# Queries and keys come out of their products turned, odd heads pair with their neighbours, and four smaller changes

**Trace summary.** One profiled execution on the slowest core, in us unless ns is written; L12 is line 12 of the kernel. 1 busy time (PEld: TensorE's weight loads), 2 busy tenths in 40 slices (PEclk: granted clock), 3 DMA queues, 4 the chain that ended last, 5 costly groups with the idle time before them and its releaser, 6 DMA issues.

```text
span 2528.9 us, 33457 instructions
## 1 busy us (share of the span) xinstructions
PE 2430.2 (96%) x14725; PEld 1310.8 (52%) x14725; DVE 482.4 (19%) x1208; ACT 399.0 (16%) x967; POOL 108.8 (4%) x186
## 2 busy tenths in 40 slices
PE   7999999999999989999999998999999999999997
PEld 3578675487776454776756754333333333333332
DVE  3241002232001441200021523011101110101012
ACT  1330000151000141200011621111101111110111
POOL 3210100000000020100000200000000000000000
PEclk9899999979999999999997998999999999999999
DMA  9547723614434263344424233999999999999994
GB/s 293 194 44 155 273 91 130 220 47 168 142 132 146 94 226 117 108 153 139 146 83 168 76 141 135 369 390 371 357 368 392 336 377 383 379 349 369 391 372 158
DMA packets 244388, 567.89 MB, mean 225 GB/s; under 512 B 10224, under 2 KB 21680, under 8 KB 244240
## 3 DMA queue, kind: packets, MB, share of 16 engines
q1 hardware_dynamic: 232352, 532.24, 57.5%
q0 software_dynamic: 11888, 33.46, 6.1%
HBM read 556.49 MB, written 9.18 MB: 224 GB/s over the span
## 4 chain that ended last, share of the span: by engine, by line
PE 93%; ACT 3%; DVE 2%; issue 1%; DMA 0%; DVEq 0%; POOL 0%; SPq 0%; ACTq 0%
PE ps_d L1300 15%; PE ps_a L900 13%; PE ps_x L1327 8%; PE ps_s L1300 8%; PE ps_a L1092 7%; PE ps_d L1092 7%; PE ps_x L1109 4%; PE ps_s L1109 4%; PE ps_x L1333 4%; PE ps_x L1007 3%; PE ps_s L942 3%; PE ps_x L942 3%; PE ps_a L1076 2%; PE ps_a L989 2%; PE ps_d L1076 2%; PE ps_s L1284 1%
## 5 line engine op out<-in xcount | busy, mean ns | idle before, releaser
L900 PE MATMUL ps_a<-slots,hT 128*128 128x512 f32 (+4 forms) x672 | 282.7, 579 | 17.6 <-ACT hT L1543 9.8
L1327 PE MATMUL ps_x<-slots,PT 128*32 128x512 f32 x1792 | 212.9, 592 | 0.8 <-ACT PT L1714 0.8
L900 PEld LDWEIGHTS ps_a<-slots,hT 128*128 128x128 f32 x672 | 129.0, 199 | 162.9 <-issue 148.0
L1300 PE MATMUL ps_d<-slots,hT 128*32 128x512 f32 x1792 | 195.8, 593 | 0.6 <-ACT hT L1664 0.6
L1300 PE MATMUL ps_d<-slots,N 128*32 128x512 f32 x1792 | 196.0, 593 | 0.0
L1092 PE MATMUL ps_a<-hT,slots 128*128 128x256 f32 x864 | 192.7, 381 | 3.1 <-issue 3.1
L1092 PE MATMUL ps_d<-hT,slots 128*128 128x256 f32 x864 | 190.9, 379 | 0.0
L1092 PEld LDWEIGHTS ps_a<-hT,slots 128*128 128x128 f32 x864 | 165.0, 191 | 31.2 <-issue 9.1
L1092 PEld LDWEIGHTS ps_d<-hT,slots 128*128 128x128 f32 x864 | 164.2, 190 | 22.3
L2407 DVE TENSOR_TENSOR proj<-proj,ps_d 128x512 f32<-128x512 f32 x33 | 22.7, 688 | 598.3 <-PE ps_d L1092 524.3
L1327 PEld LDWEIGHTS ps_x<-slots,PT 128*32 128x32 f32 x1792 | 58.1, 110 | 133.0 <-issue 133.0
(11 more groups left out here) (349 smaller groups left out, 2310.1 us busy)
## 6 DMA issues: line engine op xcount, KB each, us to landing
slots<-in_moe_w_gate SPq DMA_DIRECT2D x56, 2048.0 KB, 9.5
slots<-in_moe_w_up SPq DMA_DIRECT2D x56, 2048.0 KB, 10.9
slots<-in_moe_w_down SPq DMA_DIRECT2D x56, 2048.0 KB, 11.3
slots<-in_ffn_w_gate_up SPq DMA_DIRECT2D x20, 2048.0 KB, 9.9
slots<-in_ffn_w_down SPq DMA_DIRECT2D x10, 2048.0 KB, 8.5
slots<-in_w_in SPq DMA_DIRECT2D x8, 2048.0 KB, 8.6
slots<-in_ff_w_gate SPq DMA_DIRECT2D x5, 2048.0 KB, 8.1
slots<-in_ff_w_up SPq DMA_DIRECT2D x5, 2048.0 KB, 7.8
```

The source lines that it names most:

```text
L900: last = pe.matmul(b[:, 0:c], lhs[:, k, t * P:(t + 1) * P], v[:, k, :], start=(k == 0), stop=(k == s["k"] - 1))
L1300: last = pe.matmul(b[TILE * j:TILE * j + TILE, :], x_of[i][:, k, TILE * c:TILE * c + TILE], views[w][:, k, :], start=(k == 0), stop=(k == ...
L1327: last = pe.matmul(b0[TILE * j:TILE * j + TILE, :], mine(f + o, c), v[:, f + o, 512 * half:512 * half + 512], start=(first and o == 0), st ...
```

**Old kernel.**

| | us |
|---|---|
| median of three runs | 2506.47 |
| the profiled execution | 2530.67 |
| its span | 2528.9 |
| TensorE (PE) busy | 2430.2 (96%) |
| VectorE busy | 482.4 (19%) |
| ScalarE busy | 399.0 (16%) |
| chain that ended last, share on PE | 93% |
| mean granted TensorE clock | 0.973 |

**Task.**

```python
def cross_attention(x, mem, w_q, w_k, w_v, w_o):
    ...
    lg = jnp.einsum('bshd,bmhd->bhsm', q, k).astype(jnp.float32) * X_HEAD_DIM ** -0.5
    p = jax.nn.softmax(lg, axis=-1).astype(v.dtype)
    o = jnp.einsum('bhsm,bmhd->bshd', p, v).reshape(B, S, X_HEADS * X_HEAD_DIM)
    return o @ w_o

def odd_mixer(x, w_in, pe_k, w1_k, w2_k, pe_v, w1_v, w2_v, w_out, rel_table):
    q, kc, vc, ks, vs, kw, vw, gl = split_cols(x @ w_in, ODD_WIDTHS)
    ...
    lg = jnp.einsum('bsghd,bngd->bghsn', qg, kc).astype(jnp.float32) * scale + bias_c
    p_cmp = jax.nn.softmax(jnp.where(valid_c, lg, NEG_INF), axis=-1) * valid_c
    ...
    return gt[..., 0:1] * o_cmp + gt[..., 1:2] * o_slc + gt[..., 2:3] * o_win
```

**Patch.**

- Queries and keys of the neighbourhood, the differential, both cross attentions and the queries of the odd layer are products with 128 weight columns stationary and the tokens moving (`across`), so they land head width first; ScalarE scales them as it copies, and no `prepare` follows. Values in the same block of weights keep the old form (`along`). Where such a product follows a norm, it goes by halves of 128 tokens.
- The odd layer pairs heads 2p and 2p+1, which share keys; the keys stand twice, once in each half of the partitions.
- The first product after a norm waits for the halves of the turned tile one after the other.
- The bias of the compressed keys takes 4 products in place of 30, and its second half of tokens shares them.
- The even layer's bias tiles have two more places, in a part of `proj`.
- The transposes and the small turn of the odd layer's compression use another ring of PSUM banks.

```diff
+    def across(c, at, scale=1.0):
+
+        return dict(c=c, at=at, scale=scale, flip=True)
+
+    def along(c, at):
+
+        return dict(c=c, at=at, flip=False)
...
-        stage("linear", lhs="hT", k=KD, blocks=columns(w_in, 512), dst="proj", loose=True)
+        stage("linear", lhs="hT", k=KD, blocks=columns(w_in, 512), dst="proj", loose=True,
+              parts=[across(0, NA_Q, HD ** -0.5), across(256, NA_K)])
+        na = len(stages) - 1
...
-            preps.append(dict(src="proj", pieces=[c0, c0 + P], d=P, dst=("hT", col), scale=scale))
         for p in range(2):
-            units.append(dict(needs=[0, 1], group=0, dv=HD, jobs=[
-                dict(q=("hT", HD * j, HD, 256 * p), k=("hT", HD * j, HD, 512 + 256 * p), slot=2 * p + j,
+            units.append(dict(needs=[], flips=[(na, 0), (na, 1)], group=0, dv=HD, jobs=[
+                dict(q=("proj", HD * j, HD, NA_Q + IN_W * p), k=("proj", HD * j, HD, NA_K + IN_W * p), slot=2 * p + j,
                      v=("proj", NA_V + HD * (2 * p + j)), bias=bias("na", l, 2 * p + j)) for j in range(2)]))
         groups.append(dict(slots=4, dv=HD, out=[(0, 4, "O", 0)]))
-        for name, c0, col, scale in (("q", DF_Q, 1024, 32 ** -0.5), ("k", DF_K, 1536, 1.0)):
...
-        stage("linear", lhs="memT", k=KD, blocks=columns(a["xa_w_k_2"][i], 512), dst="proj@1152", loose=True)
+        stage("linear", lhs="memT", k=KD, blocks=columns(a["xa_w_k_2"][i], 512), dst="proj", loose=True,
+              parts=[across(0, 1152), across(256, 1408)])
         stage("linear", lhs="hT", k=KD, blocks=columns(a["xa_w_q_2"][i], 512), dst="proj", loose=True,
-              turn=("X", before), lead=1)
-        projected = len(stages) - 1
-        preps = []
-        for p in range(2):
-            preps.append(dict(src="proj", pieces=[256 * p, 256 * p + P], d=P, dst=("hT", 512 * p),
-                              scale=P ** -0.5))
-            preps.append(dict(src="proj", pieces=[1152 + 256 * p, 1280 + 256 * p], d=P,
-                              dst=("hT", 1024 + 512 * p), scale=1.0))
-        units = [dict(needs=[2 * p, 2 * p + 1], group=p, dv=P, jobs=[
-            dict(q=("hT", 0, P, 256 * h), k=("hT", 0, P, 1024 + 256 * h), v=("proj", value_at[i] + P * h), slot=h % 2,
+              turn=("X", before), lead=1, parts=[across(0, 0, P ** -0.5), across(256, 256, P ** -0.5)])
+        q = len(stages) - 1
+        units = [dict(needs=[], flips=[(q - 1, p), (q, p)], group=p, dv=P, jobs=[
+            dict(q=("proj", 0, P, 256 * p + IN_W * (h % 2)), k=("proj", 0, P, 1152 + 256 * p + IN_W * (h % 2)), v=("proj", value_at[i] + P * h), slot=h % 2,
                  bias=None) for h in (2 * p, 2 * p + 1)]) for p in range(2)]
         groups = [dict(slots=2, dv=P, out=[(0, 2, "O", 256 * p)]) for p in range(2)]
-        stage("attend", preps=preps, units=units, sets=groups, loose=True, after=[("scalar", projected)])
+        stage("attend", preps=[], units=units, sets=groups, loose=True)
         attended = len(stages) - 1
         wo = block(a["xa_w_o_2"][i].rearrange("(k p) c -> p k c", p=P), P, 4, D)
         out([(wo, 0), (wo, 512)], [(0, 1, 2), 0, 1, (2, 3, 2), 2, 3],
@@ -388,39 +392,44 @@
...
-    stage("linear", lhs="hT", k=KD, blocks=columns(w_in, 512), dst="proj", loose=True, heads=True)
+    asked = []
+
+    def queries(part):
+
+        stage("linear", lhs="hT", k=KD, blocks=columns(w_in, 512 * part + 512, first=512 * part), dst="proj", loose=True,
+              parts=[across(c, 512 * part + c, HD ** -0.5) for c in (0, 256)])
+        asked.extend([(len(stages) - 1, 0), (len(stages) - 1, 1)])
+
+    queries(0)
     stage("compress_hidden", w1=[block(a[f"od_w1_{x}_2"][0].rearrange("(j p) c -> p j c", p=P), P, 16, P) for x in "kv"],
           loose=True)
-    stage("linear", lhs="hT", k=KD, blocks=columns(w_in, 1024, first=512), dst="proj", loose=True, heads=True)
-    projected = len(stages) - 1
+    queries(1)
     stage("compress_out", w2=[block(a[f"od_w2_{x}_2"][0].rearrange("(k p) c -> p k c", p=P), P, 1, HD) for x in "kv"],
           loose=True)
-    stage("ended_scores", src=projected, loose=True, preps=[
-        dict(src="proj", pieces=[P * (2 * p + m) for m in range(2)], d=P, dst=("hT", 512 * p), scale=HD ** -0.5)
-        for p in range(4)])
+    stage("ended_scores", flips=asked, loose=True)
     memory_values(1)
     stage("ended_out", loose=True)
     staged = len(stages) - 1
-    preps = [dict(src="proj", pieces=[1280, 1536], d=P, dst=("N", 1024), scale=1.0)]
     units, groups = [], []
     for p in range(8):
-        tiles = [bias("causal", p + 8 * m) for m in range(2)]
+        tiles = [bias("causal", 2 * p + m) for m in range(2)]
         for branch in range(2):
-            units.append(dict(needs=[0], group=p, dv=HD, causal=True, jobs=[
-                dict(q=("hT", HD * m, HD, 256 * p), k=("N", HD * m, HD, 1024 + 256 * branch),
-                     v=("proj", 1408 + 256 * branch + HD * m), slot=2 * m + branch, bias=tiles[m])
+            units.append(dict(needs=[], flips=asked, group=p, dv=HD, causal=True, jobs=[
+                dict(q=("proj", HD * m, HD, 256 * (p // 2) + IN_W * (p % 2)),
+                     k=("N", HD * m, HD, 1024 + 512 * (p // 4) + 256 * branch),
+                     v=("proj", 1408 + 256 * branch + HD * (p // 4)), slot=2 * m + branch, bias=tiles[m])
                 for m in range(2)]))
         groups.append(dict(slots=4, dv=HD, gated=p))
-    stage("attend", preps=preps, units=units, sets=groups, turn_at={11: (0, 4, 1), 15: (1, 5, 3)}, loose=True,
+    stage("attend", preps=[], units=units, sets=groups, turn_at={11: (0, 1, 1), 15: (2, 3, 3)}, loose=True,
           after=[("scalar", staged)])
     attended = len(stages) - 1
-    out(a["od_w_out_2"][0], [0, (2, 6, 5), 4, 1, 5, (3, 7, 7), 2, 6, 3, 7],
-        waits={2: ("normed", attended, 5), 3: ("normed", attended, 7)})
+    out(a["od_w_out_2"][0], [0, (4, 5, 5), 1, 2, 3, (6, 7, 7), 4, 5, 6, 7],
...
-                def product(block_of, t):
+                def product(block_of, t, fresh=False):
                     w, _, c = block_of
                     v = slot(w)
                     b, n = bank(lane, "a")
                     pe.wait_ge(*emptied(lane, "a", n))
                     for k in range(s["k"]):
+                        if fresh and k in (0, 4):
+                            pe.wait_ge(*lane.of(("hT", stage_n, t, k)))
                         last = pe.matmul(b[:, 0:c], lhs[:, k, t * P:(t + 1) * P], v[:, k, :],
                                          start=(k == 0), stop=(k == s["k"] - 1))
                     last.then_inc(*lane.tick(a_full, ("full", "a", n), ("used", w)))
...
+                if "parts" in s:
+                    (w, _, _), = s["blocks"]
+                    banks = [bank(lane, "a") for _ in s["parts"]]
+                    by_tile = "turn" in s
+                    for t in range(T if by_tile else 1):
+                        if by_tile:
+                            turn_tile(s, t)
+                        v = slot(w)
+                        for m, (part, (b, n)) in enumerate(zip(s["parts"], banks)):
+                            if t == 0:
+                                pe.wait_ge(*emptied(lane, "a", n))
+                            for f in range(2):
+                                for k in range(s["k"]):
+                                    if by_tile and m == 0 and f == 0 and k in (0, 4):
+                                        pe.wait_ge(*lane.of(("hT", stage_n, t, k)))
+                                    if not part["flip"]:
+                                        last = pe.matmul(b[:, f * S:(f + 1) * S], lhs[:, k, f * P:(f + 1) * P],
+                                                         v[:, k, part["c"]:part["c"] + S], start=(k == 0),
+                                                         stop=(k == s["k"] - 1))
+                                        continue
+                                    tokens = slice(t * P, (t + 1) * P) if by_tile else slice(0, S)
+                                    last = pe.matmul(b[:, f * S + tokens.start:f * S + tokens.stop], v[:, k, part["c"] + P * f:part["c"] + P * f + P],
+                                                     lhs[:, k, tokens], start=(k == 0), stop=(k == s["k"] - 1))
+                            if t == T - 1 or not by_tile:
+                                last.then_inc(*lane.tick(a_full, ("full", "a", n), ("used", w)))
+                    return
...
             def ended_scores(s, stage_n):
-                for t in range(T):
-                    pe.wait_ge(*lane.of(("lin", s["src"], 0, t)))
-                for item in s["preps"]:
-                    prepare(item)
-                for m in range(len(s["preps"])):
-                    pe.wait_ge(*lane.of(("prep", stage_n, m)))
+                small_turn([proj[:, t, c:c + P] for c in (1280, 1536) for t in range(T)], P)
+                for made, part in s["flips"]:
```

(81 more changed lines are left out.)

143 lines of the change are left out of this document (72 added, 71 removed).

**After the run.** The edit saved 1.3% of the run time.

The kernel after took 2482.59 us, the median of five runs (2480.83 to 2484.95), against 2506.47 us before (2502.96 to 2515.52, five runs as well). The ratio is 0.9873, with a 95% interval of 0.9843 to 0.9902: 23.9 us less. In a second set of runs the kernel after took 2481.42 us (2478.81 to 2488.93) and the kernel before 2523.04 us (2511.14 to 2531.24), a ratio of 0.9840 (0.9814 to 0.9867). The medians of the kernel after agree from set to set within 1.2 us; those of the kernel before lie between 2506.47 and 2523.04 us.

The account below looks back on a forecast made before the run. TensorE, busy for 96% of the span, was taken to bound the kernel. 12 + 4 + 11 + 9 - 1 = 35 us, less 6 us for softmax waits, left 29 us: 2477 us, range 2463 to 2493 us.

Parts of the forecast that it names:

- The flipped products cost what the old ones do, and the cross attentions' queries 1 us more: Blocks of 512 columns on TensorE: 13.75 us now, 13.8 us flipped; the two cross queries after norms add about 1 us.
- Transposes worth 12 us go, with 4 us of waits around them: On TensorE 80 of 138 transposes go, 12 us, and about 4 of 5.5 us waiting for products or turned copies.
- The compressed bias gives 11 us: Compressed bias on TensorE: 60 records take 13.0 us, eight would take about 2, so 11 us go.
- Waiting for the first half of a tile gives 9 us: First product after a norm: 14.3 us in 19 waits for both halves; awaiting the first half alone removes an estimated 9.
- Six microseconds come back as waits for the softmax: In the attentions, transposes among scores hid part of the latency of probabilities; their place turns into waiting, 6 us taken off.
- the four terms: Predicted savings on TensorE: transposes 12 us, waits around them 4, compressed bias 11, first half of a tile 9.
- The way to end slower, bias tiles or flipped copies that units wait for: Attention units wait, say 1.5 us for each of some 30, giving 2517 us; slower by over 0.5% had chance 0.02.

**Why the prediction came out as it did.**

**The main cause.** The kernel went from 2506.47 to 2482.59 us because work and waits left the queue of TensorE, which is busy for 96 to 97% of the span. Put a run's span times its mean granted clock as its full-clock time: that went from 2458.4 to 2426.3 us, medians of one set of runs, 32 us less. What keeps the gain from being larger is the clock. With the first layers' queries and keys transposed again and all the rest of the change kept, the kernel took 2467.86 us against 2481.42 us, and the attentions of both first layers then ran at full clock; with the change as it is they ran at a mean of 0.74 to 0.85 in both traces. So that one part of the change costs 13.6 us on balance. It saves 5.3 us of work and loses 19 us to the clock, 17.4 us of which stand in those two attentions of the second trace (0.85 over 58 us each).

**The flipped products cost what the old ones do, and the cross attentions' queries 1 us more.** Right: 13.83 us for a block against 13.75, and 7.38 us for each tile of a cross attention's queries against 7.15, which makes 0.9 us for four tiles.

**Transposes worth 12 us go, with 4 us of waits around them.** Right in kind, and a little large. With 64 of the 80 put back, the kernel's full-clock time rose by 10.5 us, 5.3 in the first layers and about 5.2 in the cross attentions. The groups of transposes went from 138 records to 54, with four more in a group of their own. The waits for products and for turned copies went altogether, but a new one of 2 us in a first layer came in their place.

**The compressed bias gives 11 us.** The group went from 13.0 to 1.9 us in the traces, and TensorE went on from the block behind it without a wait, so that block did cover the work on VectorE. Put back alone the 60 records made the kernel 9.8 us slower (2491.18 us), but only 7.5 us of that at full clock: they had run at a granted clock of 0.50, which the row of the kernel before doesn't tell, so the term was too large by the clock's part of it.

**Waiting for the first half of a tile gives 9 us.** Right within 2 us. The waits fell from 14.3 to 6.1 us. With both halves awaited again the kernel took 2490.95 us, 9.5 us more, 7.5 us of it at full clock.

**Six microseconds come back as waits for the softmax.** This step was right in part, by another wait than the one it named. The waits for probabilities ahead of the scores, which it had in mind, fell from 10.6 to 6.4 us, and they were 6.4 us both with and without the transposes. But without the first layers' transposes TensorE waits 2.0 us in such a layer, ahead of the transposes of outputs, until ScalarE has copied turned probabilities: 4.0 us in the second trace of the kernel after. In the first it is one wait of 2.1 us, in the second layer; in the first layer, where the clock had fallen before that point, it is absent, as it is from every kernel with these transposes.

**The clock was put at nothing.** In the runs of 2506.47 and 2482.59 us it took about 9 us back, which is inferred, as the first of these has no clocks beside it. The forecast of 2477 us was 5.6 us short of the measured 2482.59 us and inside its range, partly by luck: the four terms were together too large, above all the one read from a row at half clock, gains that nothing was credited for made up for most of that, and a deduction of 6 us for the softmax stood where one for the clock belonged.

**Nothing was credited for the rest.** What was put back sums to 25.5 us at full clock, of 32. The traces point to three terms more. In the kernel before, TensorE waited 2.9 us ahead of a block of queries in the odd layer for ScalarE's copies out of the same ring of banks:

```profile
PE ps_a L900 <- ACT PT L1811: 2.9, 1, 2.9
```

The row is gone in the kernel after, whose compression uses another ring. The odd layer's own 16 transposes are among the rest as well, 2.4 us at 13.4 us for 90. And the new places for bias tiles, credited with nothing, seem worth 3.8 us. In the even layer's attention the chain of the kernel before goes through a transfer into a bias tile, which starts only when VectorE has let go of an earlier tile:

```profile
921.26 7.21 DMA bias_t<-line_scratch
```

VectorE waits 5.3 us for such transfers there and TensorE 5.6 us for probabilities; in a second trace of the same kernel it is 5.4 and 5.7 us. In all nine traces of kernels with the new places VectorE waits 2.4 to 3.8 us and TensorE 2.3 us or less. None of these three was tried by itself; they sum to 9.1 us where 6.6 are left, which is within what rounded clocks allow.

**The way to end slower, bias tiles or flipped copies that units wait for, did not occur.** The bias tiles did the opposite, as just told, and TensorE's list of waits has none for a flipped copy.

**What stays open** is what brings the clock down in the first layers' attentions. It is not the start of the attention, as far as a shift of 3.45 us goes (2486.73 us, still 0.86), and not the lack of transposes by itself: 16 that nobody reads, ahead of the first scores, gave 2488.00 us with 0.80 and 0.78, and the kernel before has real ones and fell there in both of its traces. Its records and waits up to the fall are those of the kernel with the first layers' transposes put back, which stayed at full clock. Narrow products, half as wide with twice the weight loads and with the transposes kept, gave times from 2469 to 2488 us. In the kernel before the same fall came in one layer or in both, worth 13 us. So the 13.6 us belong to this part of the change within this kernel; that the same part would cost the clock elsewhere is not shown.

**What to carry to other kernels.**

When an engine is busy for 96% of the span, a product that comes out in the layout its reader wants is worth the transposes and the waits that it removes, and so is a wait for only that half of a tile that the first product reads; put each part back alone to see it. Judge the parts separately: here the gains of the others hid one part that lost 13.6 us on balance. Before a span is compared with a span, multiply each by its mean granted clock, and read a group's time beside the clock of its stretch, since a kernel with stretches of light, short products can differ from itself by more than the change is worth (29 us between its fastest and slowest run here, against 24).

**What the runs showed of the hardware.**

- The granted clock of TensorE fell to half in stretches where the engine's records fill 97% of the time (56.46 of 58 us at a mean of 0.74), stayed there while they filled all of it (105 to 130 us in the kernel after), and came back inside the same attention. A mean of 0.74 or 0.85 is a mixture of 1.00 and 0.50.
- The falls are a property of the kernel in part: in none of ten runs of two kernels with the change and the first layers' transposes put back did the clock take more than 37.1 us, in none of eleven of the kernel after less than 47.1. With the products narrow as well, four runs lost 37.0 to 57.2 us. The kernel before had 42.5 to 73.4 us, and times from 2502.96 to 2532.26 us from the same instructions, while its full-clock time stayed within 2454 to 2463 us.
- Sixty small records of 32 rows and 16 columns took 12.9 us at a granted clock of 0.50, the same in the kernel before and when put back, and the eight of 128 rows and 64 columns that replace them 1.9 us.
- The narrow form of a product, 64 records of 256 columns with twice the weight loads, took 13.83 us against 13.75 us for 32 records of 512 columns. The Trainium skill, "TensorE: Matmul & The Clock Gate", "Architectural detail: the array is 16× 32×32, not 1× 128×128", says that loads of weights can run ahead of products in flight; the trace agrees, since twice the loads cost 0.08 us in a block.
